# Last two layers: unscaled probabilities, with their sums carried into the head norm

## The edit

The exponentials are no longer divided by their row sums. A product of a block of ones with the transposed exponentials gives each head's row sum on the 64 partitions of that head, in a PSUM bank (7) that is held out of the ring; ScalarE squares it with a scale of 1e-3, which makes it the squared sum times 1e-6. This tile then goes through the same averaging product (`blk64`) as the squared outputs, into the same bank, and the norm's own epsilon is zero for the two softmax groups. The transposes now wait for the exponentials and run two heads behind the scores, where they ran three behind.

```diff
--- before.py
+++ after.py
@@ -55,6 +55,7 @@
 FILL = {"out": 4, "layer norm": 7, "rms norm": 3}
 CHUNK = 4 * P
 WHOLE_BLOCKS = 4
+SUMS = 7
 GROUPS = (0, 2, 1, 3)
 GATE_PIECES = {"hgrn": (24, 8, (10, 10, 10, 10, 8, 8, 4, 4)), "gla": (40, 12, (8, 8, 6, 6, 4, 4, 4, 4))}
 
@@ -276,7 +277,7 @@
         pick = sb("pick", [8, 8], F32R)
         ident_r = sb("ident_r", [P, P], F32R)
         banks = [ctx.enter_context(nc.psum_tensor(f"bank{i}", [P, 512], F32)) for i in range(8)]
-        C_LN_EPS, C_RMS_EPS, C_QSCALE, C_HALFPI, C_ONE = 0, 1, 2, 3, 4
+        C_LN_EPS, C_RMS_EPS, C_QSCALE, C_HALFPI, C_ONE, C_ZERO = 0, 1, 2, 3, 4, 7
 
         def flat(ap):
 
@@ -1271,8 +1272,16 @@
                     nc.tensor.matmul(b[:, T:TRI], later[:, :], l1[:, T:TRI], start=True, stop=True)\
                         .then_inc(*pe_four.tick("tail", layer, h))
 
+                def prob_sums(n):
+                    m, h = n // 4, n % 4
+                    b = psum.bank("sums", layer, m) if h else psum.claim(pe, "sums", layer, m, bank=SUMS)
+                    pe.wait_ge(*act_four.at("probs", layer, n))
+                    values(b[64 * (h % 2):64 * (h % 2) + 64, (h // 2) * T:(h // 2 + 1) * T],
+                           ones[:, 0:64], ones[:, 0:64], at[:, n, :]).then_inc(*pe_four.tick("sums", layer, m))
+
                 pe.wait_ge(*dve_setup.at("score mask"))
-                for n in range(8 + 3):
+                psum.held = SUMS
+                for n in range(8 + 2):
                     if n < 8:
                         b = psum.claim(pe, "score", layer, n)
                         pe.wait_ge(*dve_four.at("roped", layer, 1 if n < 4 else 5))
@@ -1289,10 +1298,12 @@
                             stick_scores(n // 2)
                     if n in (1, 3):
                         ssm_scores(n // 2)
-                    if n >= 3:
-                        n -= 3
+                    if n >= 5:
+                        prob_sums(n - 5)
+                    if n >= 2:
+                        n -= 2
                         b = psum.claim(pe, "probs", layer, n)
-                        pe.wait_ge(*dve_four.at("normalised", layer, n))
+                        pe.wait_ge(*act_four.at("exp", layer, n))
                         p = prob(n)
                         nc.tensor.transpose(b[:, 0:HALF], p[:, 0:HALF], ident[:, :])
                         nc.tensor.transpose(b[:, HALF:T], p[:, HALF:T], ident[:, :])
@@ -1302,8 +1313,11 @@
                             tail(n // 2 - 1)
                 tail(3)
 
-                psum.next = 4
+                psum.held, psum.next = None, 4
                 for m in (0, 1, 3, 2):
+                    if m == 1:
+                        for n in (5, 6, 7):
+                            prob_sums(n)
                     b = psum.claim(pe, "o", layer, m)
                     pe.wait_ge(*(act_four if m < 3 else dve_four).at("causal", layer, m))
                     mats = at if m < 2 else at2
@@ -1314,9 +1328,12 @@
                     last.then_inc(*pe_four.tick("o", layer, m))
                 for m in (0, 1, 3, 2):
                     b = psum.claim(pe, "o2", layer, m)
+                    if m < 2:
+                        pe.wait_ge(*act_four.at("sums", layer, m))
+                        nc.tensor.matmul(b[:, :], blk64[:, :], stat[:, m, :], start=True, stop=False)
                     pe.wait_ge(*act_four.at("o2", layer, m))
                     if m < 3:
-                        nc.tensor.matmul(b[:, :], blk64[:, :], two(sq, m), start=True, stop=True)\
+                        nc.tensor.matmul(b[:, :], blk64[:, :], two(sq, m), start=(m == 2), stop=True)\
                             .then_inc(*pe_four.tick("o2", layer, m))
                     else:
                         nc.tensor.matmul(b[:, 0:T], ones[:, :], sq[:, 6, :], start=True, stop=False)
@@ -1542,7 +1559,7 @@
                 keep(m[:, :, 1, :], [[-2 * h, P // (2 * h)], [0, h]], 0, 1)
                 keep(m[:, :, 1, :], [[2 * h, P // (2 * h)], [0, h]], h - 1, -1)
             settled()
-            g.memset(const[:, 7:8], 0.0).then_inc(*pool_setup.tick("constants"))
+            g.memset(const[:, C_ZERO:C_ZERO + 1], 0.0).then_inc(*pool_setup.tick("constants"))
 
             unit = 0
 
@@ -2107,33 +2124,42 @@
                     act.wait_ge(*dve_four.at("log a", layer, h))
                     run(s, at2[:, h, :], sb_t[:, h, :], ACT.Exp, "causal", layer, 2)
 
-                for n in range(8 + 4):
+                def sums_squared(m):
+                    act.wait_ge(*pe_four.at("sums", layer, m))
+                    run(s, stat[:, m, :], psum.bank("sums", layer, m)[:, :], ACT.Square, "sums", layer, m, scale=1e-3)
+                    psum.release(s, "sums", layer, m)
+
+                for n in range(8 + 3):
                     if n < 8:
                         act.wait_ge(*dve_four.at("max", layer, n))
                         if n >= 4:
                             act.wait_ge(*pe_four.at("probs", layer, n - 4))
                         p, b = prob(n), psum.bank("score", layer, n)
-                        run(s, p[:, 0:HALF], b[:, 0:HALF], ACT.Exp, scale=score_scale(n), bias=small[:, n, 0:1], accum_out=small[:, n, 2:3])
-                        run(s, p[:, HALF:TRI], b[:, HALF:TRI], ACT.Exp, "exp", layer, n, scale=score_scale(n), bias=small[:, n, 1:2],
-                            accum_out=small[:, n, 3:4])
+                        run(s, p[:, 0:HALF], b[:, 0:HALF], ACT.Exp, scale=score_scale(n), bias=small[:, n, 0:1])
+                        run(s, p[:, HALF:TRI], b[:, HALF:TRI], ACT.Exp, "exp", layer, n, scale=score_scale(n), bias=small[:, n, 1:2])
                         psum.release(s, "score", layer, n)
                         if n % 2 == 0:
                             h = n // 2
                             act.wait_ge(*dve_four.at("z", layer, h))
                             log1p_exp(s, sb_t[:, h, :], at2[:, h, :], "log1p z", layer, h)
-                    if n in (7, 9, 11):
+                    if n in (6, 8, 10):
                         weights(n // 2 - 3)
-                    if n >= 4:
-                        n -= 4
+                    if n >= 3:
+                        n -= 3
                         act.wait_ge(*pe_four.at("probs", layer, n))
                         b = psum.bank("probs", layer, n)
 
                         run(s, at[:, n, :], b[:, 0:TRI], ACT.Copy, "causal", layer, n // 4)
+                        s.name_also("probs", layer, n)
                         psum.release(s, "probs", layer, n)
+                        if n == 6:
+                            sums_squared(0)
                 weights(3)
                 act.wait_ge(*s.now())
                 order = (0, 1, 3, 2)
                 for m in order:
+                    if m == 1:
+                        sums_squared(1)
                     if m < 3:
                         act.wait_ge(*pe_four.at("o", layer, m))
                         run(s, two(sq, m), psum.bank("o", layer, m)[:, :], ACT.Square, "o2", layer, m)
@@ -2148,8 +2174,8 @@
                 for n, m in enumerate(order):
                     act.wait_ge(*pe_four.at("o2", layer, m))
                     w, sc = (2 * T, 1.0 / 64) if m < 3 else (T, 1.0 / 256)
-                    rstd(s, stat[:, m, 0:w], psum.bank("o2", layer, m)[:, 0:w], ("o2", layer, m), sc, C_RMS_EPS,
-                         "rstd", layer, m)
+                    rstd(s, stat[:, m, 0:w], psum.bank("o2", layer, m)[:, 0:w], ("o2", layer, m), sc,
+                         C_ZERO if m < 2 else C_RMS_EPS, "rstd", layer, m)
                     if n == 1:
                         high(order[0])
                         high(order[1])
@@ -2904,12 +2930,6 @@
                         ssm_weights(n // 2)
                     if n >= 2:
                         n -= 2
-                        dve.wait_ge(*act_four.at("exp", layer, n))
-                        v.reciprocal(small[:, n, 2:4], small[:, n, 2:4]).then_inc(*s.tick())
-                        p = prob(n)
-                        dve.wait_ge(*s.now())
-                        ts(s, p[:, 0:HALF], p[:, 0:HALF], small[:, n, 2:3], ALU.mult)
-                        ts(s, p[:, HALF:TRI], p[:, HALF:TRI], small[:, n, 3:4], ALU.mult, None, None, "normalised", layer, n)
                         if n % 2:
                             h = n // 2
                             dve.wait_ge(*act_four.at("log1p z", layer, h))
```

## The program it belongs to

```python
EPS = 1e-6

def causal_softmax_attention(q, k, v, scale):
    ...
        s = jnp.einsum("bqhd,bkhd->bhqk", qi, k).astype(jnp.float32) * scale
        qpos = i * ATTN_Q_BLOCK + jnp.arange(ATTN_Q_BLOCK)
        s = jnp.where(kpos[None, :] <= qpos[:, None], s, -jnp.inf)
        pr = jax.nn.softmax(s, axis=-1).astype(v.dtype)
        return jnp.einsum("bhqk,bkhd->bqhd", pr, v)

def rms_norm(x, g):
    xf = x.astype(jnp.float32)
    y = xf * lax.rsqrt(jnp.mean(xf * xf, axis=-1, keepdims=True) + EPS)
    return (y * g.astype(jnp.float32)).astype(x.dtype)

def second_block(...):
    for l in range(2):
        h = rms_norm(x, mix_norm_g[l])
        proj = jnp.einsum("bsd,dc->bsc", h, w_in[l])
        ...
        heads = rms_norm(jnp.stack([o_moba, o_mla, o_sb], axis=2), head_out_g[l])
        mixed = jnp.concatenate([heads.reshape(bsz, seq, 3 * GROUP_WIDTH), o_ssm], axis=-1)
        x = x + jnp.einsum("bsc,cd->bsd", mixed, w_out[l])
        ...
```

## The kernel as it stood

| what | before |
|---|---|
| median of three runs | 2124.07 us (2120.09 to 2124.46) |
| profiled execution, its own time | 2125.45 us |
| profiled execution, span | 2123.6 us |
| TensorE matmul busy | 2078.8 us, 98% |
| VectorE busy | 1498.3 us, 71% |
| ScalarE busy | 891.7 us, 42% |
| chain that ended last | PE 84%, DVE 10%, ACT 3%, issue 2% |

### Profiler output for the unedited kernel

One profiled execution on the slowest core, in us unless ns is written; L12 is line 12 of the kernel. 1 busy time (PEld: TensorE's weight loads), 2 busy tenths in 40 slices (PEclk: granted clock), 3 DMA queues, 4 the chain that ended last, 5 costly groups with the idle time before them and its releaser, 6 DMA issues.

```text
span 2123.6 us, 35703 instructions
## 1 busy us (share of the span) xinstructions
PE 2078.8 (98%) x14417; PEld 1808.5 (85%) x14417; DVE 1498.3 (71%) x1949; ACT 891.7 (42%) x1174; POOL 178.1 (8%) x152
## 2 busy tenths in 40 slices
PE   8999999999999999999999999999999999999999
PEld 8988888798888798888798878887879998778998
DVE  6968754778745577754697685456688877588887
ACT  3244444334444423444323454445554334664332
POOL 6630000000000000000073300000100000100000
PEclk9999999999999999999999999999999999999999
DMA  8512665552656453655464046565325555414552
GB/s 248 179 42 80 202 195 181 176 183 97 198 179 196 161 179 120 201 195 180 147 188 142 3 149 218 184 190 156 103 68 191 178 188 167 139 50 164 194 178 100
DMA packets 267625, 333.81 MB, mean 157 GB/s; under 512 B 20562, under 2 KB 230613, under 8 KB 267493
## 3 DMA queue, kind: packets, MB, share of 16 engines
q1 hardware_dynamic: 267493, 331.93, 48.3%
HBM read 330.84 MB, written 1.05 MB: 156 GB/s over the span
## 4 chain that ended last, share of the span: by engine, by line
PE 84%; DVE 10%; ACT 3%; issue 2%; SPq 1%; DMA 0%; POOL 0%; DVEq 0%; ACTq 0%
PE bank L586 47%; PE bank L554 25%; DVE pj L2199 2%; PE bank L1065 2%; ACT stat L1590 1%; PE bank L827 1%; PE bank L921 1%; PE bank L991 1%; PE bank L1146 1%; DVE w_hi L2238 1%; PE bank L637 1%; DVE sq L2199 1%; DVE pj L2193 1%; DVE w_lo L2240 1%; DVE pj L2189 1%
## 5 line engine op out<-in xcount | busy, mean ns | idle before, releaser
L2240 DVE TENSOR_TENSOR w_lo<-ring,w_hi 128x2048 fp32r<-128x2048 f32 (+2 forms) x289 | 615.3, 2131 | 371.8 <-ACT w_hi L1635 369.4
L1635 ACT ACTIVATE w_hi<-ring 128x2048 fp32r<-128x2048 f32 (+1 forms) x220 | 418.9, 1905 | 469.0 <-PE bank L586 287.3
L586 PE MATMUL bank<-w_lo,xh 128*128 128x512 f32 x992 | 267.0, 392 | 0.0
L586 PE MATMUL bank<-w_hi,xl 128*128 128x512 f32 x896 | 240.8, 391 | 1.0 <-DVE xl L2189 0.7
L586 PE MATMUL bank<-w_hi,xh 128*128 128x512 f32 x896 | 241.1, 391 | 0.6 <-ACT xh L1590 0.6
L554 PE MATMUL bank<-xh,w_lo 128*128 128x256 f32 (+2 forms) x1832 | 241.7, 284 | 0.0
L554 PE MATMUL bank<-xh,w_hi 128*128 128x256 f32 x1752 | 234.6, 287 | 0.8 <-ACT xh L1590 0.7
L554 PEld LDWEIGHTS bank<-xh,w_lo 128*128 128x128 f32 (+2 forms) x1832 | 228.6, 191 | 1.0
L554 PE MATMUL bank<-xl,w_hi 128*128 128x256 f32 x1752 | 229.3, 284 | 0.0
L554 PEld LDWEIGHTS bank<-xh,w_hi 128*128 128x128 f32 x1752 | 220.2, 191 | 9.6 <-issue 6.7
L554 PEld LDWEIGHTS bank<-xl,w_hi 128*128 128x128 f32 x1752 | 218.0, 191 | 1.0 <-issue 0.7
(11 more groups left out here) (325 smaller groups left out, 2439.1 us busy)
## 6 DMA issues: line engine op xcount, KB each, us to landing
ring<-in_ffn_w_in_dram SPq DMA_DIRECT2D x264, 512.0 KB, 4.5
ring<-in_ffn_w_down_dram SPq DMA_DIRECT2D x88, 512.0 KB, 4.1
ring<-in_gdn_w_in_dram SPq DMA_DIRECT2D x64, 512.0 KB, 5.0
ring<-in_ffn_w_out_dram SPq DMA_DIRECT2D x44, 512.0 KB, 3.7
ring<-in_w_in_dram SPq DMA_DIRECT2D x40, 512.0 KB, 4.7
ring<-in_hgrn_w_in_dram SPq DMA_DIRECT2D x32, 512.0 KB, 4.5
ring<-in_gla_w_in_dram SPq DMA_DIRECT2D x24, 512.0 KB, 4.7
ring<-in_gdn_w_out_dram SPq DMA_DIRECT2D x16, 512.0 KB, 4.4
```

What stands on the lines that cost most here:

```text
L586: m = nc.tensor.matmul(bank[:, 0:width], xin[:, k0 + k, rows_of], w[:, k, c * width:(c + 1) * width], start=(first and step == 0 and k == ...
L1635: nc.scalar.activation(taken(high_part(u), u), taken(ring[:, u % RING, :], u), ACT.Copy).then_inc(*act_hi.tick())
L2240: v.tensor_tensor(w_lo[:, u % RING, 0:share], w[:, 0:share], high[:, 0:share], ALU.subtract).then_inc(*dve_lo.tick())
```

## On the chip

The kernel needs nearly the same time, 0.24% more.

The changed kernel takes 2126.22 us (median of 20 runs), the kernel before in the same sessions 2121.01 us (20 runs). The ratio is 1.0024, with a 95% interval of 1.0017 to 1.0030: some 5 us slower, where 6 us faster was forecast (2118 us, reckoned from 2124.07, the median of the three runs known then). One of the 20 runs of the changed kernel took 5293.29 us, far from all others, and the ratio leaves it out. The profiled execution took 2126.46 us with a span of 2124.8 us. That of the kernel before, at 2125.45 us, was longer than any of its 20 timed runs (2117.80 to 2125.21), so the two spans alone show too small a difference.

A forecast was written before the change was run, and what follows sets the result against it. VectorE was taken to bound the two mixer stages; 4.0 us removed less 1.0 us of paid sums gave 3.0 us per layer, 6 us in two layers: 2118 us, range 2112.5 to 2122.5.

The forecast's parts named there:

- a budget of 2 us: Mixer stages, TensorE: of eight added sum products per layer, three are paid, 1.0 us per layer; other additions fall into waits.
- What is removed: VectorE chain in the mixer stages: a reciprocal and two multiplications per head, 0.67 us for six of eight blocks, 4.0 us per layer.
- The held bank: TensorE waits for ScalarE's first square before the fifth sum, ahead of the last transposes; put within the gain, no size.
- The price of a sum: TensorE: a value product pair takes 0.33 us, so eight sum products add 2.6 us per layer.
- Five of the eight in time when it waits anyway: TensorE in each mixer stage: five of the eight sum products run while it waits anyway, so they are not paid.
- Two more averaging products fall into waits: Added averaging products, two passes of up to 610 ns each, cost nothing because they fall into waits.
- Three sums behind the first value product: TensorE: three of the eight sum products stand behind the first value product and are paid, 1.0 us per layer.
- The opposite case that the prediction named: TensorE's in-order queue: sums and bank delay transposes, 5 us a layer against 4, about 2128 us; slower by over 0.2%: 0.12.
- The slower rate: In the opposite case, TensorE runs at the slower of its rates, where sums and bank cost 5 us a layer.

## Review

### Why the prediction was wrong

The kernel became slower because the sums that replace VectorE's normalising stand for the most part on the path that sets the end, and the prediction let most of them fall into waits. With the sums, their squares and their averaging products left out, the changed kernel takes 2117.35 us, 0.21% less than before; with them, 2126.22, 0.24% more. The added work thus costs 0.45%, 9.5 us, against a budget of 2 us (1.0 per layer).

- **What is removed** was sized about right. I took 0.67 us of normalising for six heads per layer, 8 us in all. Without sums and with all eight PSUM banks in the ring the kernel takes 2113.11 us, a ratio of 0.9956 (0.9943 to 0.9970), 9.3 us less; by the trace a mixer stage goes from 37.56 us, at the full granted clock throughout, to 34.17, which is 6.8 us in two. This holds for the normalising together with the accumulator reads and the earlier transposes, which were not tried apart.
- **The held bank** was noted and put "within the gain", with no size. Holding bank 7 out of the ring took 0.23%, 4.9 us, of that gain in the runs without sums (their intervals touch), and 1.67 us per layer in their traces: a score product then waits 0.9 us for ScalarE to copy transposed probabilities out of the bank that it needs.
- **The price of a sum** was read from the wrong rows. 0.33 us was half of two value products that ran side by side in the two halves of the array. The sums in the loop are issued alone: 0.80 us each. Issued in pairs, two took 0.81.
- **"Five of the eight in time when it waits anyway"** failed in part. The first sum, ahead of the seventh score product, is indeed hidden: that product started 13.65 us into the stage with it, and 13.66 with no sums at all. But the wait that hides it, 0.9 us, is the one that the held bank makes; without sums and with eight banks the product started at 12.46. The second sum delays the eighth score product by 0.80 us. The fifth has to wait until ScalarE has squared the first four, whose bank it takes over, and the last transposes and the last tail stand behind it in TensorE's queue: moved behind the first value product, it gave back 1.18 us per layer in the trace, and the kernel took 2123.93 us, a ratio of 1.0011. That wait also swallows what the sums before it could save: with the first four in pairs it grew from 0.7 to 1.5 us, and the kernel took 2126.0 us, no different within the intervals.
- **"Two more averaging products fall into waits"** failed. They alternate with the old ones in front of the head norm. Without them the trace is 1.06 us per layer shorter from the first value product on, and the time was 2124.99 us, with an interval that overlaps the change's.
- **Three sums behind the first value product**, priced at 1.0 us, take two pairs' time, 1.29 us by the traces: four sums in that place ended no later.

Added up for one layer by the traces: 0.80 ahead of the eighth score product, 1.61 from there to the first value product, 2.35 behind it, of which 1.06 is averaging and 1.29 the three sums. That is 4.75 us for the whole stage, less the 1.72 that the change without sums is shorter than before: 3.03 us per layer, 6.1 in two. Why the timed 5 us is smaller is not settled. Executions of the kernel before have stretches at half the clock in these stages, as both of its profiles show (two such stretches make a stage 3.25 us longer), but that does not explain it alone: among the executions on record with a mean granted clock of 1.000, the kernel before took 2119.4 us (median of 8) and the changed one 2124.3 (median of 5), 4.9 us apart, and by their spans 5.65 (2116.95 and 2122.60).

The opposite case that the prediction named, sums and bank holding up the transposes at 5 us a layer, came near the 4.75 us of the traces, but partly by luck. The slower rate that it assumed was not there: the granted clock in the stages of the changed kernel's profile was 1.00. And 2.35 of the 4.75 us stand behind the transposes, where holding them up has no part.

Not tried alone: the transposes two heads behind the scores instead of three, and a place for the sums' bank that leaves eight for the ring. The share of the early sums in the waits for the banks is not told apart either.

### What to carry to other kernels

Work moved off the engine that bounds a stage has to be priced on the engine that takes it over by what that engine has left after the move: here TensorE idled 4.5 of 37.6 us before, 2.6 of 35.8 once the normalising was gone, and was handed 6.7 us of products (busy 39.86 us with them, 33.21 without). The busy time alone is not the price, though: with the first four sums in pairs TensorE was busy 38.17 us, and the stage still took 40.60. Where the products stand in the queue counts as well. An instruction's price is to be read from rows in which its neighbours are the same as they will be, since half-width products cost half when two stand together. A bank that is held out of a ring, and a wait placed ahead of other work in an in-order queue, are costs with a size of their own, and each deserves its own line in the sum.

### What the runs showed of the hardware

Two 64-column products issued one behind the other into different halves of the partitions took 0.81 us for two heads, and one head alone 0.80. The granted clock of TensorE fell to half (1.2 instead of 2.4 GHz) for stretches of 3.4 us within the stages of the kernel before, in three of the four stages profiled, after TensorE had waited for VectorE; in the stages of the changed kernel, where TensorE hardly waits, it stayed at 1.00. Such waits alone do not decide it: the fourth stage before had 3.7 us of them and no slow stretch, and in two variants of the changed kernel (without averaging, and with the fifth sum moved) a stretch set in just ahead of the second stage, where the trace shows no wait of TensorE in the 16 us before it. So a change that fills TensorE's gaps with work can look free in one pair of profiles (40.82 us with slow stretches before, 40.59 after) and cost 3 us against an undisturbed stage.
